# A hybrid decoder step: the next group's output projection and first norm ahead of the finished group's final norm and transposes

## The chip, the core and the metric

The kernel runs on one core of one Trainium2 chip. The metric is the device time of one execution in microseconds (us). Engines are named as in the profile: PE is TensorE, DVE is VectorE, ACT is ScalarE, POOL is GpSimd, and SP issues most of the transfers.

## The reference

One layer of a decoder with three parallel head groups, for a prompt of 2048 tokens and 8 sequences of 4 sampled tokens (32 in all), everything in float32, model width 1024:

```python
x = x + jnp.concatenate([o_a, o_b, o_c], axis=-1) @ p['w_out']
x = x + mem_attend(rmsnorm(x, p['norm_mem']), mem_k, mem_v, p['mem_wq'], p['mem_wo'])
f, ffn_buf = conv_ffn(rmsnorm(x, p['norm_ffn']), ffn_buf, p['ffn_w_in'], p['ffn_conv_w'],
                      p['ffn_conv_b'], p['ffn_w_out'])
x = x + f
```

`o_a` comes from a gated delta rule (6 heads), `o_b` from differential attention (4 heads), `o_c` from RWKV-7 (6 heads). `conv_ffn` splits `h @ w_in` into a gate and a value of 2816 columns each, takes the gate through a causal convolution of width 3 along the tokens, and multiplies silu(gate) by the value before the second product. Behind the layer stands a final RMSNorm; all states and caches are outputs too.

## The kernel before

The change lies in the last part of the program, which I call the dense part. It takes the 2080 tokens in five groups of 384, 416, 416, 416 and 448 (`GROUPS`; the last holds the sampled tokens), numbered 0 to 4 (`c`). The residual stream of a group lies transposed in `f_xT`, channels by tokens, in 8 blocks of 128 channels.

The function `feed_lanes` has a list `plan` of items, which is run through once per group, and a generator for each engine that does its share of each item in this order:

- `op` 0 to 7: the output projection, one block of 128 channels each. PE multiplies a block of `w_out` with `f_h` (here the mixed heads, loaded from `o_t`) and adds the token rows `f_xs` through an identity; ACT copies the result to `f_xT` and squares it, POOL sums the squares.
- `ns` 0: a matmul with ones sums over channels; ACT makes the reciprocal root (`f_rstd`), DVE writes the normed stream to `f_h`.
- `wq` 0 to 3, then for each of four quarters of the group `sc` (scores against the memory), `nrm` (softmax), `tp` (transposes), `pv`; then `wo` 0 to 7 and `ns` 1.
- `fg` f and `fv` f for f from 0 to 21: gate and value blocks. ACT copies the gate and runs the sigmoid of the gate before it (`gate`, three activations), DVE does the convolution of this one (`conv`) and the product of the one before (`product`). `fo` 0 to 7 comes behind f = 8, `fo` 8 to 15 behind f = 15, `fo` 16 to 23 at the end; DVE adds each to `f_xT`.
- `ns` 2: the final norm, in place in `f_xT`; `ft` 0 to 4: transposes back to token rows (8 a quarter), evicted by ACT to `res` (two slots), stored by SP.
- `gap` items hold nothing but two special cases; they take a place in the order.

A block of `op`, `wq`, `fg`, `fv` or `fo` is 14 or 16 matmul records in the profile (8 more small ones in an `op`), one of `wo` is 8. Two banks of PSUM take turns. Weights come through a ring of four tiles that SP fills in the order of the blocks. SP loads the next group's `f_h` at `gap` 9, behind `fo` 23 (`inputs`), once the recurrences have stored the tokens that it needs.

Into this run two recurrences of 13 tiles with 128 tokens each (`gdn_lanes`, called D here, and `rwkv_lanes`, called R), on six other banks of PSUM. A tile has 24 or 25 slots: pre, proj or n, mid, flip, A, Ak or X0, RV, five pairs Y and W (a triangular inverse), KS, SA and OD for each half, post and back. Group 0 has four tiles, groups 1 to 3 have three each, group 4 has none; in group 4 the memory attention of the sampled tokens (`memory_lanes`) and closing transposes (`closing_lanes`) are fed in instead. Each slot has work on several engines that depends on the slots before it.

Nothing decides the order at run time. Every lane has a list of places, numbers in which the whole part is the group and the fraction is how far along the group's list; `merge` sorts all lanes by place and writes each engine's instructions in that order, and each engine runs its instructions strictly in it. The recurrence slots of group c lie evenly in c to c + 0.92 (`spread`).

```python
places += [c + 0.92 * (k + 0.5) / n for k in range(n)]
```

Lines of the profile that the text names: L3493 matmuls of `op`, `wq`, `fg`, `fv`; L3498 token rows; L3506 `ns`; L3514 `sc`; L3542 `wo`; L3551 `fo`; L3561 `ft`; L3646 their evictions; L3669 norms on DVE; L3680 to L3715 convolution and product; L3751 the additions; L3772 the sums of squares. Of the recurrences: L2625, L2628 and L2636 are R's flip, L3045 and L3052 D's, L2518 is X0 (and part of RV), L3109 and L2717 are the back transposes of D and R, L2830 the scans at the start of R's mid, L3120 and L2728 activations of D and R, L3175 and L2795 their products and sums on DVE.

Of the kernel before, what the change touches and what calls it, by code (L numbers as in the profile page):

```python
# [14 lines left out]
P = 128  # L15
# [3323 lines left out]
def feed_lanes(nc, st, pr, C):  # L3339
# [20 lines left out]

    h = st.sb("f_h", [P, KD, GM])
    xT = st.sb("f_xT", [P, KD, GM])
    W = st.sb("f_W", [P, RING, KD, P])
# [25 lines left out]
    units = []  # L3389
    for c in range(NCH):  # L3390
        for kind, j in plan:
            if kind in ("sc", "tp"):
                units += [(kind, c, 2 * j + x) for x in range(2)]
            elif kind == "ft":
                if j < len(sub(c)):
                    units += [(kind, c, 2 * j + x) for x in range(2)]
            elif kind not in ("gap", "nrm"):
                units.append((kind, c, j))
    number = {u: n for n, u in enumerate(units)}
# [15 lines left out]
    def sp_lane(sp):  # L3415
# [34 lines left out]
        inputs(0)  # L3450
        for c in range(NCH):
            for kind, j in plan:
                if (kind, c, j) in w_number:
                    done = w_number[(kind, c, j)]
                    weights(done + RING)
                if kind == "op" and j < 7:
                    rows_of(c, j + 1)
                if kind == "gap" and j == 9 and c + 1 < NCH:
                    inputs(c + 1)
                if kind == "ft" and j < len(sub(c)):  # L3460
                    at, n = sub(c)[j]
                    E.wait(sp, "ftk", c, 2 * j + 1)
                    dst = pr.y_p[GROUP_AT[c] + at:GROUP_AT[c] + at + n, :] if n > NS else pr.y_s
                    sp.dma_start(dst, res[0:n, j % 2, :]).then_inc(stored[j % 2], 16)
                yield
        for s in range(2):
# [13 lines left out]
    def pe_lane(pe):  # L3480
        def step(c, kind, j):
# [71 lines left out]
            if kind == "ft" and j < len(sub(c)):  # L3553
                at, n = sub(c)[j]
                for x in range(2):
                    u = (kind, c, 2 * j + x)
                    free(pe, u)
                    if j == 0:
                        E.wait(pe, "yT", c, 4 * x + 3)
                    for k in range(4):  # L3560
                        mm = pe.transpose(bank(u)[0:n, k * P:(k + 1) * P], xT[:, 4 * x + k, at:at + n], pr.ident[:, :])  # L3561
                    mm.then_inc(E.sem[kind], 1)

        for c in range(NCH):
            for kind, j in plan:
                step(c, kind, j)
                yield

    def act_lane(act):
        def square(c, w, m):  # L3570
            G = GROUPS[c]
            n = 8 * w + m
            if m == 0:
                if w or c:
                    E.wait(act, "ns", c, w - 1)
                act.activation(acc[:, 0:G], xT[:, m, 0:G], ACT.Square).then_inc(E.sem["sq"], 1)
                return
            if m > 2:
                E.wait(act, "add", c, 7 * w + m - 3)
            act.activation(sq[:, m % 2, 0:G], xT[:, m, 0:G], ACT.Square).then_inc(E.sem["sq"], 1)  # L3580

        def step(c, kind, j):
            u, G = (kind, c, j), GROUPS[c]
            if kind == "op":
                E.wait(act, "op", c, j)
                act.activation(xT[:, j, 0:G], bank(u)[:, 0:G], ACT.Copy).then_inc(E.sem["opk"], 1)
# [71 lines left out]

        for c in range(NCH):
            for kind, j in plan:  # L3660
                step(c, kind, j)
                yield

    def dve_lane(dve):
        def normed(c, w, gains, dst, name, base):
            G = GROUPS[c]
            E.wait(dve, "rstd", c, w)
# [49 lines left out]
        def step(c, kind, j):  # L3717
# [26 lines left out]
            if kind in ("wo", "fo"):  # L3744
                E.wait(dve, kind, c, j)
                m = j % 8
                if kind == "fo":
                    E.wait(dve, "wok", c, m)
                    if j >= 8:
                        E.wait(dve, "fok", c, j - 8)  # L3750
                dve.tensor_tensor(xT[:, m, 0:G], xT[:, m, 0:G], bank(u)[:, 0:G], ALU.add).then_inc(E.sem[kind + "k"], 1)  # L3751
            if kind == "fv":
# [7 lines left out]
        dve.wait_ge(cleared, 1)  # L3760
        for c in range(NCH):
            for kind, j in plan:
                step(c, kind, j)
                yield

    def pool_lane(pool):
        def add(c, w, m):
            if m:
                E.wait(pool, "sq", c, 8 * w + m)
                if m > 1:  # L3770
                    E.wait(pool, "add", c, 7 * w + m - 2)
                pool.tensor_tensor(acc[:, 0:GROUPS[c]], acc[:, 0:GROUPS[c]], sq[:, m % 2, 0:GROUPS[c]], ALU.add).then_inc(E.sem["add"], 1)  # L3772

        for c in range(NCH):
            for kind, j in plan:
                if kind == "op":
                    add(c, 0, j)
                if kind == "wo":
                    add(c, 1, j)
                if kind == "fo" and j >= 16:  # L3780
                    add(c, 2, j - 16)
                yield

# [204 lines left out]
def build(nc, ins, outs, upto=99):  # L3988
# [11 lines left out]
    with Stage(nc) as st:  # L4000
# [22 lines left out]
        with Stage(nc) as ds:  # L4023
# [131 lines left out]
            with Stage(nc) as ms:  # L4155
# [131 lines left out]
                with Stage(nc) as ls:  # L4287
# [13 lines left out]
                    with Shared(ls, ()) as second:  # L4301
# [16 lines left out]
                                            (outs[17][0].rearrange("b j c -> (b j) c"), f_rows[2:, :])])  # L4318
                    f_at = [(n + 0.5) / len(F_.plan) for n in range(F_.slots)]
# [12 lines left out]
                    q_at = F_.plan.index(("gap", 1)) / len(F_.plan)  # L4332
                    o_at = F_.plan.index(("gap", 5)) / len(F_.plan)
                    in_last = lambda item, by: NCH - 1 + (F_.plan.index(item) + by) / len(F_.plan)
                    z_at = [in_last(("fg", 1 + n // 2), 0.7 + n % 2) for n in range(len(z_jobs))]
                    z_at += [in_last(("fg", max(f + 2, 13)), 0.8 + 0.01 * f) if f + 2 < FB else
                             in_last(("fo", 16), 0.8 + f - FB) for f in range(FB)]
                    z_at += [in_last(("fo", 20), 0.8)]
                    m_at = [NCH - 1 + 0.01] + [NCH - 1 + q_at + (o_at - q_at) * n / L_ for L_ in [M_.slots] for n in range(L_ - 1)]
                    with nc.Block() as block:  # L4340
# [79 lines left out]
```

## Time and profile before

| | |
|---|---|
| three runs | 5814.06 us median, 5811.03 to 5820.93 |
| profiled execution | 5813.6 us, span 5811.9 us |
| PE busy | 5255.0 us, 90% of the span |
| DVE, ACT, POOL busy | 40%, 26%, 12% |
| mean granted clock of PE | 0.926 of full |

Busy time of PE counts matmuls at either clock; a pause of PE costs its length and may be followed by a stretch at half the clock. The dense part starts at about 2243 us of the span; the boundaries between its groups lie near 3011, 3728, 4441 and 5154 us.

### The profile page before, as it was taken

To read this page: it belongs to the slowest core of one execution; us is meant where nothing else is said; L and a number is where in the kernel's file an instruction comes from. 1 tells how busy PE (TensorE), PEld (TensorE's weight loads), DVE (VectorE), ACT (ScalarE), POOL (GpSimd) and SP (SyncE) were. 2 spreads that over 40 slices of the span, in tenths; PEclk is the share of its full clock that TensorE was granted. 3 is DMA by queue.
4 is the path that set the end of the run, shared out by engine and by line. 5 is a ranking of instruction groups with operands and counts; after the bars stand their busy time and mean duration, and the time that the engine had idled before them with its cause. 6 is when DMAs were issued, how large, how long until landed. Compare 5 with 4: busy or idle time off the path is not lost.

```text
span 5811.9 us, 91907 instructions
## 1 busy us (share of the span) xinstructions
PE 5255.0 (90%) x35274; PEld 3277.1 (56%) x35274; DVE 2329.3 (40%) x5433; ACT 1498.6 (26%) x3423; POOL 717.5 (12%) x935
## 2 busy tenths in 40 slices
PE   8989899996788667899989999999999899988998
PEld 5644445554556455666656555565555655656454
DVE  1156665553445423453434433343433534221322
ACT  3234543332222201221222221222212222112112
POOL 0012221111323201100101101011001110000000
PEclk9989999998989767799998999999999899997999
DMA  3110111104878523022231222312223122241232
GB/s 99 48 31 31 33 34 35 35 31 147 246 229 252 147 40 94 25 84 74 83 88 46 78 76 84 98 46 80 76 84 105 35 84 75 73 135 55 81 89 72
DMA packets 747337, 487.66 MB, mean 84 GB/s; under 512 B 78191, under 2 KB 728431, under 8 KB 746868
## 3 DMA queue, kind: packets, MB, share of 16 engines
q1 hardware_dynamic: 674134, 384.95, 23.2%
q10 hardware_dynamic: 60480, 63.27, 3.4%
q0 software_dynamic: 12288, 33.57, 1.9%
q8 instruction: 281, 4.60, 0.3%
q14 instruction: 154, 1.26, 0.1%
HBM read 432.57 MB, written 49.09 MB: 83 GB/s over the span
## 4 chain that ended last, share of the span: by engine, by line
PE 54%; DVE 4%; ACT 1%; issue 1%; DMA 1%; POOL 1%; SPq 0%; DVEq 0%; ACTq 0%; POOLq 0%
PE s_f_b L3493 27%; PE s_f_b L3551 11%; PE s_f_b L3542 2%; PE s_bank L2523 2%; PE s_bank L2530 2%; PE s_bank L2529 1%; DVE s_r_o L2795 1%; PE s_f_b L3532 1%; PE s_f_b L3498 1%; PE s_f_b L3514 0%; PE s_bank L2711 0%; PE s_bank L2666 0%; PE s_bank L3873 0%; PE s_bank L2708 0%; PE s_bank L3104 0%
## 5 line engine op out<-in xcount | busy, mean ns | idle before, releaser
L3493 PE MATMUL s_f_b<-s_f_h,s_f_W 128*128 128x416 f32 (+2 forms) x4480 | 1648.5, 523 | 26.3 <-DMA s_f_h<-o_t 17.1
L3493 PEld LDWEIGHTS s_f_b<-s_f_h,s_f_W 128*128 128x128 f32 x4480 | 845.2, 193 | 704.8 <-issue 585.8
L3551 PE MATMUL s_f_b<-s_f_a,s_f_W 128*128 128x416 f32 (+2 forms) x1760 | 640.0, 520 | 0.1
L539 PE MATMUL s_p_acc<-s_hT,s_p_W 128*128 128x416 f32 x1600 | 625.4, 538 | 6.8 <-DMA s_p_W<-in_w_in_dram 6.8
L3551 PEld LDWEIGHTS s_f_b<-s_f_a,s_f_W 128*128 128x128 f32 x1760 | 330.8, 191 | 266.2 <-issue 221.4
L539 PEld LDWEIGHTS s_p_acc<-s_hT,s_p_W 128*128 128x128 f32 x1600 | 299.4, 196 | 285.8 <-issue 269.3
L3751 DVE TENSOR_TENSOR s_f_xT<-s_f_xT,s_f_b 128x416 f32<-128x416 f32 (+2 forms) x160 | 93.7, 587 | 596.3 <-PE s_f_b L3551 531.4
L928 ACT ACTIVATE s_prob<-s_s_ps,s_ntop 128x512 f32<-128x512 f32 (+3 forms) x320 | 196.7, 620 | 369.1 <-DVE s_ntop L979 368.9
L3772 POOL TENSOR_TENSOR s_f_ex<-s_f_ex,s_f_mix 128x416 f32<-128x416 f32 (+2 forms) x105 | 112.2, 1069 | 1363.5 <-ACT s_f_mix L3580 1363.0
L3623 ACT ACTIVATE s_f_raw<-s_f_b 128x416 f32<-128x416 f32 (+2 forms) x110 | 56.9, 518 | 771.5 <-PE s_f_b L3493 771.5
L976 DVE TENSOR_REDUCE s_ntop<-s_s_ps 128x2 f32<-128x1024 f32 (+3 forms) x160 | 169.9, 1062 | 64.2 <-PE s_s_ps L876 61.7
L1213 PE MATMUL s_tp<-s_ident,s_K 128*128 128x128 f32 x1024 | 158.7, 303 | 33.2 <-DMA s_K<-in_cache_diff_k_dram 21.0
L3633 ACT ACTIVATE s_f_val<-s_f_b 128x416 f32<-128x416 f32 (+2 forms) x110 | 56.9, 517 | 461.6 <-PE s_f_b L3493 457.5
L1187 POOL DMA_DIRECT2D s_V<-in_cache_diff_v_dram x256 | 139.3, 544 | 274.1 <-issue 271.1
L876 PE MATMUL s_s_ps<-s_kT,s_qT 32*128 32x512 f32 (+3 forms) x640 | 163.2, 587 | 0.0
L1213 PEld LDWEIGHTS s_tp<-s_ident,s_K 128*128 128x128 f32 x1024 | 126.0, 155 | 53.3 <-issue 40.1
L1056 POOL TENSOR_SCALAR s_prob<-s_prob,s_alpha 128x512 f32<-128x512 f32 (+3 forms) x160 | 103.6, 663 | 275.3 <-DVE s_alpha L1006 272.5
L3542 PE MATMUL s_f_b<-s_f_a,s_f_W 128*128 128x416 f32 (+2 forms) x320 | 127.0, 551 | 0.9 <-DVE s_f_a L3742 0.9
L3580 ACT ACTIVATE s_f_mix<-s_f_xT 128x416 f32<-128x416 f32 (+2 forms) x105 | 57.7, 551 | 271.7 <-DVE s_f_xT L3751 270.6
L3236 DVE TENSOR_TENSOR s_g_sq<-s_g_sq,s_bank 128x384 f32<-128x384 f32 x52 | 28.8, 554 | 246.0 <-PE s_bank L2530 246.0
L1401 DVE COPY s_kT<-s_tp 128x512 f32<-128x512 f32 x128 | 88.2, 689 | 90.2 <-PE s_tp L1213 89.3
L886 PEld LDWEIGHTS s_tp<-s_ident,s_prob 128*128 128x128 f32 x544 | 67.6, 142 | 95.5 <-DVE s_prob L1014 51.1
(787 smaller groups left out, 7905.9 us busy)
## 6 DMA issues: line engine op xcount, KB each, us to landing
s_f_W<-in_ffn_w_in_dram SPq DMA_DIRECT2D x220, 512.0 KB, 3.8
s_K<-in_cache_diff_k_dram SPq DMA_DIRECT2D x384, 128.0 KB, 3.3
s_f_W<-in_ffn_w_out_dram SPq DMA_DIRECT2D x80, 448.0 KB, 3.8
s_V<-in_cache_diff_v_dram POOLq DMA_DIRECT2D x256, 128.0 KB, 3.8
s_V<-in_cache_diff_v_dram ACTq DMA_DIRECT2D x192, 128.0 KB, 3.7
cols_t<-s_p_out ACTq DMA_DIRECT2D x100, 208.0 KB, 1.9
s_f_W<-in_w_out_dram SPq DMA_DIRECT2D x40, 512.0 KB, 4.6
s_f_W<-in_ffn_w_out_dram SPq DMA_DIRECT2D x40, 512.0 KB, 4.1
```

The lines of the kernel that those rows point to most:

```text
L539: mm = pe.matmul(self.acc[n % 2][:, 0:CH], self.W[:, u, k, :], self.hT[:, k, c * CH:(c + 1) * CH], start=(k == 0), stop=(k == KD - 1))
L876: mm = pe.matmul(s_ps[hh][:, m, 0:wd], qT[r:r + 32, b, i * P:(i + 1) * P], kT[r:r + 32, b, 512 * c:512 * c + wd], start=True, stop=True)
L928: e = act.activation(prob[:, slot(n, c), r, 0:wd], s_ps[hh][:, m, 0:wd], ACT.Exp, scale=scale, bias=ntop[:, u, c, r:r + 1], accum_out=den[ ...
L976: dve.tensor_reduce(ntop[:, u, c, 2 * hh:2 * hh + 2], s_ps[hh][:, :, 0:wd], AX.X, ALU.max)\
L1187: pool.dma_start(V_[:, g % VG, i, :], vp[page_of(pool, g, i)].rearrange("a p h d -> p (a h d)"))\
L1213: mm = pe.transpose(dst[:, i, :], K[:, g % KG, i, h * P:(h + 1) * P], pr.ident[:, :])
L2523: mm = pe.matmul(self.view(bank)[r, h, :], self.AM[b % 2][r, h, :], self.X[r, h, :], start=True, stop=True)
L2530: mm = pe.matmul(self.view(bank_xt)[r, h, :], self.Y[r, h, :], self.XT[r, h, :], start=True, stop=True)
L3493: mm = pe.matmul(bank(u)[:, 0:G], w[:, k, :], h[:, k, 0:G], start=(k == 0), stop=(k == KD - 1 and kind != "op"))
L3542: mm = pe.matmul(bank(u)[:, 0:G], w[:, k, :], qT[:, k, 0:G], start=(k == 0), stop=(k == MH - 1))
L3551: mm = pe.matmul(bank(u)[:, 0:G], w[:, k, :], a[:, f % NA, 0:G], start=(k == 0), stop=(k == len(part) - 1))
L3772: pool.tensor_tensor(acc[:, 0:GROUPS[c]], acc[:, 0:GROUPS[c]], sq[:, m % 2, 0:GROUPS[c]], ALU.add).then_inc(E.sem["add"], 1)
```

## The change

The items are put into one list `order` of tuples (kind, group, number), made of one segment per group. The first segment starts with its own `op` and `ns` 0. Every segment but the last then ends with `op` 0 to 5 of the next group, its own `ns` 2, `op` 6 and 7 and `ns` 0 of the next group, and its own `ft`. The residual tile is doubled (`xT_of(c)`), the sums of the first norm use the other half of `f_ex`, `res` moves to the end of the tile `f_a`. SP loads the next group's `f_h` at `fo` 16. The recurrence slots are spread over 0.80 of a segment. The load of the memory keys and values in group 4 keeps its place at the head of that group's list, which now begins with `wq` 0.

```diff
-    plan = [("op", m) for m in range(8)] + [("gap", 0), ("ns", 0)] + [("wq", j) for j in range(4)] + [("gap", 1)]
+    plan = [("wq", j) for j in range(4)] + [("gap", 1)]
...
-    plan += [("gap", 7), ("gap", 8)] + [("fo", m) for m in range(16, 24)] + [("gap", 9), ("ns", 2), ("gap", 10)]
-    plan += [("ft", i) for i in range(5)] + [("gap", 11)]
-    L.plan, L.slots = plan, len(plan) * NCH
+    plan += [("gap", 7), ("gap", 8)] + [("fo", m) for m in range(16, 24)]
+
+    opened = lambda c: [("op", c, m) for m in range(8)]
+    closed = lambda c: [("ft", c, i) for i in range(5)] + [("gap", c, 11)]
+
+    def segment(c):
+        first = opened(0) + [("gap", 0, 0), ("ns", 0, 0)] if c == 0 else []
+        items = first + [(kind, c, j) for kind, j in plan]
+        if c == NCH - 1:
+            return items + [("gap", c, 9), ("ns", c, 2), ("gap", c, 10)] + closed(c)
+        return items + opened(c + 1)[:6] + [("ns", c, 2)] + opened(c + 1)[6:] + [("ns", c + 1, 0), ("gap", c, 10)] + closed(c)
+
+    segments = [segment(c) for c in range(NCH)]
+    order = [item for s in segments for item in s]
...
+    L.places = [c + (n + 0.5) / len(s) for c, s in enumerate(segments) for n in range(len(s))]
...
-    xT = st.sb("f_xT", [P, KD, GM])
+    xTs = st.sb("f_xT", [P, 2, KD, GM])
+    xT_of = lambda c: xTs[:, c % 2, :, :]
...
-    res = flat[0:Q, 0:2048].rearrange("p (u d) -> p u d", u=2)
+    res = flat[0:Q, NA * GM - 2048:NA * GM].rearrange("p (u d) -> p u d", u=2)
...
-    sq, acc = mix, ex[:, 0, :]
+    sq, sums = mix, lambda w: ex[:, 1 if w == 0 else 0, :]
...
-                if kind == "gap" and j == 9 and c + 1 < NCH:
-                    inputs(c + 1)
+            if kind == "fo" and j == 16 and c + 1 < NCH:
+                inputs(c + 1)
...
+            if m == 1 and w == 0 and c:
+                E.wait(act, "add", c - 1, 20)
...
+                if j == 0 and c:
+                    E.wait(act, "yT", c - 1, 7)
...
-                if c and j == 0:
-                    for s in range(2):
-                        act.wait_ge(stored[s], 16 * 2 * c)
                 E.wait(act, "wq", c, j)
...
+                if c and j == 0:
+                    for s in range(2):
+                        act.wait_ge(stored[s], 16 * 2 * c)
...
-                            places += [c + 0.92 * (k + 0.5) / n for k in range(n)]
+                            places += [c + 0.80 * (k + 0.5) / n for k in range(n)]
...
-                    m_at = [NCH - 1 + 0.01] + [NCH - 1 + q_at + (o_at - q_at) * n / L_ for L_ in [M_.slots] for n in range(L_ - 1)]
+                    m_at = [NCH - 1 + 0.001] + [q_at + (o_at - q_at) * n / L_ for L_ in [M_.slots] for n in range(L_ - 1)]
```

## Rows read from the trace of the kernel before

**Rows 1.** The page's first line.

```profile
span 5811.9 us, 91907 instructions
```

**Rows 2.** Table of stretches, three boundaries: busy us of PE, PEld, DVE, ACT, POOL; clock, DMA.

```profile
3003.10:3019.00 15.90, 7.71 (x35) 5.18 (x35) 5.12 (x11) 5.81 (x11) 1.95 (x2) 0.68 0.49 157
...
3718.90:3736.30 17.40, 7.77 (x34) 5.29 (x34) 5.45 (x11) 5.83 (x11) 2.01 (x2) 0.71 0.47 145
...
5145.70:5163.20 17.50, 7.79 (x35) 5.35 (x35) 5.18 (x9) 5.90 (x11) 1.06 (x1) 0.71 0.50 159
```

**Rows 3.** Timeline of PE, second boundary: start, us, instructions [idle before, ended by].

```profile
3721.31 0.94 PE L3506 MATMUL s_f_b<-s_f_ex,s_ones 128*128 128x416 f32 x2 [2.45 <-issue]
...
3728.24 4.63 PE L3561 MATMUL s_f_b<-s_ident,s_f_xT 128*104 128x128 f32 x20 [1.18 <-DVE s_f_xT L3669]
...
3736.34 1.23 PE L3493 MATMUL s_f_b<-s_f_h,s_f_W 128*128 128x416 f32 x2 [1.14 <-issue]
```

**Rows 4.** Timeline of PE, start of group 4.

```profile
5189.58 1.47 PE L3498 MATMUL s_f_b<-s_ident,s_f_xs 104*128 104x104 f32 x10 [3.62 <-DMA s_f_xs<-in_x_sample_dram]
...
5200.05 6.28 PE L3493 MATMUL s_f_b<-s_f_h,s_f_W 128*128 128x448 f32 x16
...
5232.24 1.86 PE L3506 MATMUL s_f_b<-s_f_ex,s_ones 128*128 128x448 f32 x2 [2.45 <-POOL s_f_ex L3772]
5236.34 4.07 PE L3493 MATMUL s_f_b<-s_f_h,s_f_W 128*128 128x448 f32 x5 [2.24 <-DVE s_f_h L3669]
```

**Rows 5.** Waits of PE in group 2: who, for whom, total us, times, longest.

```profile
PE s_bank L2717 <- DVE s_r_o L2795: 9.9, 2, 5.0
PE s_bank L2625 <- DVE s_r_ksq L2795: 3.4, 1, 3.4
...
PE s_f_b L3506 <- POOL s_f_ex L3772: 2.1, 2, 1.3
```

**Rows 6.** Timelines of PE and DVE, end of the second tile in group 0.

```profile
2541.11 15.75 PE L3493 MATMUL s_f_b<-s_f_h,s_f_W 128*128 128x384 f32 x48
...
2549.14 0.56 DVE L3175 TENSOR_TENSOR s_g_o<-s_g_o,s_g_oss 128x384 f32<-128x384 f32 x1 [5.17 <-ACT s_g_oss L3120]
...
2560.92 0.90 PE L2717 MATMUL s_bank<-s_ident,s_r_o 128*128 128x128 f32 x3 [3.73 <-DVE s_r_o L2795]
```

**Rows 7.** Timelines in group 2: mid to flip of the second tile; one convolution and product.

```profile
3919.27 2.11 DVE L2830 TENSOR_TENSOR_SCAN s_r_G<-s_scan,s_r_sig 128x128 f32<-128x128 f32 x3
...
3925.54 1.44 PE L2625 MATMUL s_bank<-s_ones_half,s_r_ksq 128*128 128x2 f32 x6 [3.38 <-DVE s_r_ksq L2795]
...
3929.60 0.90 PE L2636 MATMUL s_bank<-s_ident,s_r_Kt 128*128 128x128 f32 x3 [0.68 <-DVE s_r_bs L2859]
...
4079.74 0.15 DVE L3680 COPY s_f_raw<-s_f_halo 128x2 f32<-128x2 f32 x1
...
4082.82 0.59 DVE L3715 TENSOR_TENSOR s_f_a<-s_f_mix,s_f_val 128x416 f32<-128x416 f32 x1
```

**Rows 8.** Timeline of PE in group 0, attention part: end of flip, start of X0.

```profile
2428.77 1.44 PE L3052 MATMUL s_bank<-s_incl,s_g_gB 64*64 64x64 f32 x21
...
2440.57 1.55 PE L2518 MATMUL s_bank<-s_eye,s_g_E 64*64 64x64 f32 x24 [6.44 <-DVE s_g_E L3175]
```

**Rows 9.** Timelines of PE and DVE in group 2: two FFN blocks, post and back.

```profile
4142.42 11.34 PE L3493 MATMUL s_f_b<-s_f_h,s_f_W 128*128 128x416 f32 x32
...
4150.88 0.56 DVE L3175 TENSOR_TENSOR s_g_o<-s_g_o,s_g_oss 128x384 f32<-128x384 f32 x1 [6.62 <-ACT s_g_oss L3120]
...
4159.03 0.90 PE L2717 MATMUL s_bank<-s_ident,s_r_o 128*128 128x128 f32 x3 [4.95 <-DVE s_r_o L2795]
```

**Rows 10.** Waits of PE in group 0.

```profile
PE s_bank L2717 <- DVE s_r_o L2795: 20.1, 4, 6.0
PE s_f_b L3493 <- DMA s_f_h<-o_t: 17.1, 1, 17.1
```

**Rows 11.** Timeline of PE, one `sc` of group 1.

```profile
3116.38 1.97 PE L3514 MATMUL s_f_b<-s_mK_T,s_f_a 128*104 128x256 f32 x8
```

More of the change, by code:

```diff
@@ L3356, in feed_lanes @@
             plan += [("fo", m + (f > 8) * 8) for m in range(8)]
[L3357 to L3359 removed]
+    plan += [("gap", 7), ("gap", 8)] + [("fo", m) for m in range(16, 24)]
[9 more added lines that the diff above has]
+    order = [item for s in segments for item in s]
+    L.segments, L.slots = segments, len(order)
+    L.place = lambda kind, j, by=0.5: NCH - 1 + (segments[-1].index((kind, NCH - 1, j)) + by) / len(segments[-1])
+    L.places = [c + (n + 0.5) / len(s) for c, s in enumerate(segments) for n in range(len(s))]
     h = st.sb("f_h", [P, KD, GM])
[L3362 removed]
+    xTs = st.sb("f_xT", [P, 2, KD, GM])
+    xT_of = lambda c: xTs[:, c % 2, :, :]
     W = st.sb("f_W", [P, RING, KD, P])
@@ L3389, in feed_lanes @@
     units = []
-    for c in range(NCH):
-        for kind, j in plan:
-            if kind in ("sc", "tp"):
-                units += [(kind, c, 2 * j + x) for x in range(2)]
[L3394 to L3398, printed above, removed]
+    for kind, c, j in order:
+        if kind in ("sc", "tp"):
+            units += [(kind, c, 2 * j + x) for x in range(2)]
+        elif kind == "ft":
+            if j < len(sub(c)):
+                units += [(kind, c, 2 * j + x) for x in range(2)]
+        elif kind not in ("gap", "nrm"):
+            units.append((kind, c, j))
     number = {u: n for n, u in enumerate(units)}
@@ L3450, in sp_lane @@
         inputs(0)
[L3451 to L3457, printed above, removed]
-                if kind == "gap" and j == 9 and c + 1 < NCH:
-                    inputs(c + 1)
[L3460 to L3465, printed above, removed]
+        for kind, c, j in order:
+            if (kind, c, j) in w_number:
+                done = w_number[(kind, c, j)]
+                weights(done + RING)
+            if kind == "op" and j < 7:
+                rows_of(c, j + 1)
+            if kind == "fo" and j == 16 and c + 1 < NCH:
+                inputs(c + 1)
+            if kind == "ft" and j < len(sub(c)):
+                at, n = sub(c)[j]
+                E.wait(sp, "ftk", c, 2 * j + 1)
+                dst = pr.y_p[GROUP_AT[c] + at:GROUP_AT[c] + at + n, :] if n > NS else pr.y_s
+                sp.dma_start(dst, res[0:n, j % 2, :]).then_inc(stored[j % 2], 16)
+            yield
         for s in range(2):
@@ L3505, in step @@
                 free(pe, u)
-                pe.matmul(bank(u)[:, 0:G], pr.ones[:, :], acc[:, 0:G], start=True, stop=True).then_inc(E.sem[kind], 1)
+                pe.matmul(bank(u)[:, 0:G], pr.ones[:, :], sums(j)[:, 0:G], start=True, stop=True).then_inc(E.sem[kind], 1)
             if kind == "sc":
@@ L3560, in step @@
                     for k in range(4):
-                        mm = pe.transpose(bank(u)[0:n, k * P:(k + 1) * P], xT[:, 4 * x + k, at:at + n], pr.ident[:, :])
+                        mm = pe.transpose(bank(u)[0:n, k * P:(k + 1) * P], xT_of(c)[:, 4 * x + k, at:at + n], pr.ident[:, :])
                     mm.then_inc(E.sem[kind], 1)
[L3564 to L3567, printed above, removed]
+        for kind, c, j in order:
+            step(c, kind, j)
+            yield
     def act_lane(act):
         def square(c, w, m):
-            G = GROUPS[c]
+            G, xT = GROUPS[c], xT_of(c)
             n = 8 * w + m
             if m == 0:
-                if w or c:
+                if w:
                     E.wait(act, "ns", c, w - 1)
-                act.activation(acc[:, 0:G], xT[:, m, 0:G], ACT.Square).then_inc(E.sem["sq"], 1)
+                act.activation(sums(w)[:, 0:G], xT[:, m, 0:G], ACT.Square).then_inc(E.sem["sq"], 1)
                 return
+            if m == 1 and w == 0 and c:
+                E.wait(act, "add", c - 1, 20)
             if m > 2:
@@ L3657, in gate @@
             act.activation(e, e, ACT.Exp, scale=-1.0).then_inc(E.sem["sig"], 1)
[L3659 to L3662, printed above, removed]
+        for kind, c, j in order:
+            step(c, kind, j)
+            yield
     def dve_lane(dve):
         def normed(c, w, gains, dst, name, base):
-            G = GROUPS[c]
+            G, xT = GROUPS[c], xT_of(c)
             E.wait(dve, "rstd", c, w)
@@ L3750, in step @@
                         E.wait(dve, "fok", c, j - 8)
-                dve.tensor_tensor(xT[:, m, 0:G], xT[:, m, 0:G], bank(u)[:, 0:G], ALU.add).then_inc(E.sem[kind + "k"], 1)
+                x = xT_of(c)[:, m, 0:G]
+                dve.tensor_tensor(x, x, bank(u)[:, 0:G], ALU.add).then_inc(E.sem[kind + "k"], 1)
             if kind == "fv":
@@ L3760, in dve_lane @@
         dve.wait_ge(cleared, 1)
[L3761 to L3764, printed above, removed]
+        for kind, c, j in order:
+            step(c, kind, j)
+            yield
     def pool_lane(pool):
@@ L3771, in add @@
                     E.wait(pool, "add", c, 7 * w + m - 2)
[L3772 to L3782, printed above, removed]
+                acc = sums(w)[:, 0:GROUPS[c]]
+                pool.tensor_tensor(acc, acc, sq[:, m % 2, 0:GROUPS[c]], ALU.add).then_inc(E.sem["add"], 1)
+        for kind, c, j in order:
+            if kind == "op":
+                add(c, 0, j)
+            if kind == "wo":
+                add(c, 1, j)
+            if kind == "fo" and j >= 16:
+                add(c, 2, j - 16)
+            yield
     L.E, L.qT, L.samp = E, qT, samp
@@ L4318, in build @@
                                             (outs[17][0].rearrange("b j c -> (b j) c"), f_rows[2:, :])])
-                    f_at = [(n + 0.5) / len(F_.plan) for n in range(F_.slots)]
+                    f_at = F_.places
                     def spread(lane):
@@ L4331, in build @@
                     d_at, r_at = spread(D_), spread(R_)
[L4332 to L4338, printed above, removed]
-                    m_at = [NCH - 1 + 0.01] + [NCH - 1 + q_at + (o_at - q_at) * n / L_ for L_ in [M_.slots] for n in range(L_ - 1)]
+                    q_at, o_at = F_.place("gap", 1, 0), F_.place("gap", 5, 0)
+                    z_at = [F_.place("fg", 1 + n // 2, 0.7 + n % 2) for n in range(len(z_jobs))]
+                    z_at += [F_.place("fg", max(f + 2, 13), 0.8 + 0.01 * f) if f + 2 < FB else
+                             F_.place("fo", 16, 0.8 + f - FB) for f in range(FB)]
+                    z_at += [F_.place("fo", 20, 0.8)]
+                    m_at = [NCH - 1 + 0.001] + [q_at + (o_at - q_at) * n / L_ for L_ in [M_.slots] for n in range(L_ - 1)]
                     with nc.Block() as block:
```

4 lines of the change are left out of this document (2 added, 2 removed).

## Prediction

> **What bounds the kernel now.** I read the page first: one core, a span of 5811.9 us [rows 1], with 1.7 us around it in the profiled run of 5813.6. Then the table of stretches, cut at the ends of the token groups, the timeline of TensorE (PE) inside those stretches, and the table of waits of one group. From 2243 us to the end runs the dense part: five token groups, with 13 recurrence tiles (D for the gated delta rule, R for RWKV) fed in between. PE takes its work in order, so a group costs its matmuls plus the time in which the next one waits, plus what a lower clock costs after a pause.
>
> Each group ends in a pause: 15.9 us between the last block of `fo` and the first of `op` at the first boundary, 17.4 to 17.6 at the other three, with PE busy for less than half of it and a mean clock of 0.68 to 0.71 of full [rows 2]. The reader sees why in the timeline: the last addition's square and sum (2.45 us), the norm's matmul, the norm itself, 32 transposes with their evictions and stores, all in a row; `op` 0 waits behind and starts at the lower level, 0.6 us a matmul [rows 3] instead of 0.35 [rows 9]. The last boundary costs more, because no recurrence is left to fill in: `op` 2 waits 3.62 us for rows of x, the norm ahead of `wq` waits 2.45 and 2.24 us, and `wq` 0 runs at 0.81 us a matmul against 0.39 [rows 4].
>
> Inside a group PE waits for the recurrences. In a middle group the `back` transposes wait 9.9 us in two of three tiles, `flip` 3.4 [rows 5]. A wait is what is left of a chain on VectorE (DVE), ScalarE and POOL once the dense blocks between two recurrence slots are used up. Which blocks these are is set by the order alone.
>
> **The boundary, part by part.** Moved: the 8 blocks of `op` with their copies, squares and POOL adds, their weights and x rows on the SP queue, and the first norm; they go ahead of the finished group's norm and transposes. The second residual buffer and the other square sum only make that legal. Matmuls, bytes and instruction counts stay.
>
> Before, beyond blocks and recurrence work: the pauses 15.9 + 17.4 + 2 x 17.5 = 68.3 [rows 2]; four starts at the lower clock, an estimate of 1.7 each from about 7 matmuls at 0.26 more [rows 3, 9], 6.8; at three boundaries the norm ahead of `wq` with 0.8 of wait (2.1 in two waits, the longer 1.3 [rows 5]) and 0.94 of matmul [rows 3], 5.2; at the last 3.62, the block behind it at the lower clock 1.6, from the end of `op` 7 (5232.2 less its wait, 5229.8) to `wq` 0 at 5236.3 6.5, and 5 matmuls of `wq` 0 at 0.42 more = 2.1 [rows 4], 13.8. Together 94.1 us.
>
> After, at each boundary: the final norm's matmul 0.94, between `op` 5 and 6, its other steps hidden by `op` 0 to 5 and by `op` 6 and 7 (over 5.6 us a block [rows 9]); then `op` 7's copy, square and add, 2.45 with nothing in between [rows 4]; the first norm's matmul 0.94; 32 transposes. 28 of them took 8.1 us with the waits for stores, and 20 alone 4.63 [rows 3], so 32 cost 7.4 (the rate of the 20) to 9.2 (that of the 28); I take 8.0, as all their data is ready. The first norm's DVE work lies beside them. One start at the lower clock, 1.7. Sum 14.0, four times 56. The boundary gains 38 (33 to 41).
>
> The pause repeats at every group on the engine that ought to be full. The Trainium skill, "Perfetto Trace Analysis", section "Optimization Strategy", says that such repeated bubbles can mean too little memory for the next tile to be allocated. By that the second buffer would take the whole 94 away; by the rows it takes 38, since the transposes and their stores stay in PE's order.
>
> SP: the load of the next group's `h` moves from behind `fo` 23 to `fo` 16. SP waits there for the recurrence's last store, then goes on to the weights of `fo` 21; 8 blocks of 5 us lie ahead of `op` 0, so I cost it at nothing. Uncovered, such a load cost 17.1 once [rows 10]. The memory K and V loads now go out at `wq` 0, behind the x rows, which removes the 3.62.
>
> **What the moved fraction costs.** Because `h` is needed earlier, the recurrence slots are spread over 0.80 of a group's list instead of 0.92. I wrote both orders out from the lists. In groups 1 to 3 all slots now lie between `wq` 0 and `fo` 16: 15 long blocks (8 `op`, 7 `fo`) no longer lie among them. Tile by tile, per group:
>
> Third tile, `back`. Order after: OD1, `fg` 21, post D, `fv` 21, post R, back. Group 0 has the same today with a third block, `fg` 4: 48 matmuls in 15.75 us, then a wait of 3.73. ScalarE's norm step of D queues behind `fg`'s gate (DVE goes on at 2549.1), then DVE's convolution and product, then R's post until 2560.9 [rows 6]. Without that third block 3.73 + 5.25 = 9.0, less 0.4 because a block here is 5.67 [rows 9]: 8.5 (7.5 to 9.5). Today this wait is absent, three `fo` blocks cover it: R's two waits in rows 5 belong to the other tiles.
>
> Third tile, `flip`. Order after: `fg` 11, mid, `fv` 11, flip. From the first scan to flip's first matmul DVE needs 6.3, to its last transposes 10.3, with one addition of 0.6 between [rows 7]. Now a convolution and product, 3.7 [rows 7], stand in its place, so 13.4. Less `fv` 11 (5.67) and 1.7 of own matmuls: 6.0 (4, the convolution alone, to 8). Today nothing, as two blocks lie there.
>
> First tile, start. Order after: flip, `sc` 0, A, Ak, X0, in the attention part where a block is 2 us [rows 11]; before, flip to X0 lay among `op` 5 to 7. The chain over POOL took 10.4 in group 0, of which PE sat idle 6.44 with no block between [rows 8]. With `sc` 0 and a faster clock for its own matmuls 5.5, and 2 for small waits at flip, Y1 and tp: 7.5 (3 to 10).
>
> First tile, `back`. Order after: `wo` 1, post, `wo` 2, back. From DVE's resumption to `back` 8.15 [rows 9], before it an addition and two D steps of some 0.57 and ScalarE's two small ones, 2.35 (an estimate): 10.5. One `wo` (half of 5.67) and back's D half cover 3.3; 7.2 against 5.0 [rows 5]: 2.2 (0 to 3).
>
> Second tile, `back`: 10.5 less one `fg` and 0.5 is 4.3 against 4.95 [rows 9]: -0.6. Its start: flip has one `wo` less, some 3 us more, while X0 and the second norm come to lie behind long blocks and lose as much: 0. Small waits that go: -0.6.
>
> Sum 23. Each new pause of over 5 us (three a group) leaves a stretch at the lower clock, 1.7 each: 5. So 28 to 29 a group, 86 for three. Group 0 keeps its `op` blocks: of its four `back` waits (20.1 together [rows 10]) one gains a long block and goes, the third tile's flip gains a convolution: about -5 (-10 to 0).
>
> 5813.6 - 38 + 86 - 5 = 5856.6, **5857 us**, 0.7% slower; the median shown is 5814.1.
>
> **Rivals.** *The squeeze is hidden and only the boundary counts.* For: most recurrence slots wait nowhere today [rows 5], and 20 to 22 FFN block pairs remain. Against: the same order waits already in group 0 [rows 6, 8]. It decides below 14 us lost per group; with none, 5814 - 38 = 5776. The Trainium skill, "TensorE: Matmul & The Clock Gate", section "Loop structure matters more than you think", calls good a loop in which the next tile's matmuls follow at once; by that rule this rival is right. The trace bears it out for the pause, not for what the recurrences lose. Chance 0.14.
>
> *The waits come only at the third tile.* The attention part would have waited for its own softmax anyway, so X0 costs nothing: (8.5 + 6.0) x 3 - 5 - 38 = 0, 5814. Chance 0.10.
>
> *The boundary gives half*, because 32 transposes wait for stores longer or `h` comes late: 5876. Chance 0.04.
>
> **How the numbers follow.** The forecast has 0.72. All lower bounds together (15 a group, -10, 41) give 5808, all upper ones (40 a group, 0, 33) 5901. The range reaches to the break-even and a little into the faster case: 5800 to 5900, leaving out about 0.13 below and 0.06 above. Some 0.2% (12 us) is what a measurement of this kernel can tell from no change. Faster 0.15, the same 0.11, slower 0.74.
>
> **What the profile after would show.** From `fo` 23 to `op` 0 no wait; between `op` 7 and `wq` 0 some 11.5 us with 2.45 of wait; no wait for x_sample. Per middle group `back` (the RWKV transposes) waits three times instead of twice, about 20 us instead of 9.9, the longest 8 to 9 just ahead of `fo` 16; `flip` waits three to four times its 3.4, and X0 some 5 in the attention part. The dense stretch from `wq` 0 to `fo` 23 gets longer by more than the boundary gives back. I would be wrong if the last tile's `back` waits under 3 us, or if X0 in the attention part shows under 2.

## The result, and the profile after

The changed kernel takes 5853.05 us (median of 4 runs, 5829.21 to 5861.24) against 5815.82 for the kernel before beside it: a ratio of 1.0056 (95% interval 1.0043 to 1.0069), 37 us slower. Run again unaltered among the experiments it gave 5838.74 us and 1.0038 (1.0028 to 1.0047). Forecast were 5857 and slower. For the repeat 5853 (5845 to 5857) had been expected, which missed. The profiled run was the quickest of the first four (5829.21 us), so the rows below show 16 us of the loss (spans 5811.9 and 5827.6); the repeat's profile is 11 us longer, 8 of them ahead of the dense part and 3 in group 4, and no trace shows where the runs above 5850 lose the rest.

The page after begins:

```profile
span 5827.6 us, 91911 instructions
```

The timeline of PE at the second boundary, which answers to [rows 2, 3]:

```profile
3717.68 5.75 PE L3506 MATMUL s_f_b<-s_f_h,s_f_W 128*128 128x416 f32 x16
...
3724.14 5.77 PE L3506 MATMUL s_f_b<-s_f_h,s_f_W 128*128 128x416 f32 x16
...
3730.62 5.77 PE L3506 MATMUL s_f_b<-s_f_h,s_f_W 128*128 128x416 f32 x16
...
3756.55 0.88 PE L3519 MATMUL s_f_b<-s_f_ex,s_ones 128*128 128x416 f32 x2
...
3772.91 1.76 PE L3519 MATMUL s_f_b<-s_f_ex,s_ones 128*128 128x416 f32 x2 [2.33 <-POOL s_f_ex L3788]
3774.46 4.64 PE L3574 MATMUL s_f_b<-s_ident,s_f_xT 128*104 128x128 f32 x24
3781.19 1.13 PE L3574 MATMUL s_f_b<-s_ident,s_f_xT 128*104 128x128 f32 x8 [2.09 <-ACT s_f_a L3662]
3782.75 13.11 PE L3506 MATMUL s_f_b<-s_f_h,s_f_W 128*128 128x416 f32 x32 [0.43 <-issue]
```

`op` 0 follows the last `fo` with no wait; the final norm's matmul (3756.55) lies between `op` 5 and 6 and waits for nothing. Eight `op` blocks of 6.48 us (3724.14 to 3730.62) are 51.8 of the 65.1 us from 3717.68 to `wq` 0 at 3782.75: 13.2 us remain for both norms and the 32 transposes. The two `wq` blocks behind them take 13.11 us where two blocks took 11.34 [rows 9], so the start at the lower clock adds 1.8.

Waits of PE in group 2 after, which answer to [rows 5]:

```profile
PE s_bank L2717 <- DVE s_r_o L2795: 18.5, 3, 8.0
PE s_bank L2625 <- DVE s_r_ksq L2795: 5.7, 1, 5.7
PE s_bank L2518 <- DVE s_g_E L3175: 5.5, 1, 5.5
PE s_bank L2636 <- DVE s_r_bs L2859: 5.3, 3, 4.1
PE s_f_b L3537 <- DVE s_f_a L3753: 2.0, 3, 1.1
```

`back` waits three times instead of twice. Three lines of the same view of before that were not shown:

```profile
PE s_f_b L3524 <- DVE s_f_a L3738: 2.6, 2, 1.7
...
PE s_bank L2518 <- DVE s_g_E L3175: 2.2, 1, 2.2
...
PE s_bank L2636 <- DVE s_r_bs L2859: 0.9, 2, 0.7
```

The four waits of the recurrences sum to 35.0 us in the group, against 16.4 before (9.9 + 3.4 + 2.2 + 0.9). The attention's own transposes (L3524 before, L3537 after) wait 2.0 us in place of 2.6, so the waits of the recurrences come on top. The longest stands just ahead of `fo` 16, in the timeline of PE:

```profile
4386.37 11.44 PE L3506 MATMUL s_f_b<-s_f_h,s_f_W 128*128 128x416 f32 x32
4397.65 0.49 PE L3109 MATMUL s_bank<-s_ident,s_g_o 128*128 128x128 f32 x3
4406.19 0.90 PE L2717 MATMUL s_bank<-s_ident,s_r_o 128*128 128x128 f32 x3 [8.05 <-DVE s_r_o L2795]
4406.89 13.46 PE L3564 MATMUL s_f_b<-s_f_a,s_f_W 128*128 128x416 f32 x32
```

`fg` 21 and `fv` 21 run as one stretch, then PE sits still for R's post on DVE; the `fo` blocks that covered it before come behind.

### The profile page after: what moved, and what is told of

It reads as the page before. It is cut to its first block, busy times and chain, and to the rows that moved or that the text cites. A ratio compares the mean times of both kernels' runs of the same rounds, so it can differ in the third digit from the quotient of the medians.

```text
span 5827.6 us, 91911 instructions
## 1 busy us (share of the span) xinstructions
PE 5238.6 (90%) x35274; PEld 3264.3 (56%) x35274; DVE 2339.3 (40%) x5433; ACT 1494.5 (26%) x3423; POOL 716.6 (12%) x935
## 4 chain that ended last, share of the span: by engine, by line
PE 51%; DVE 6%; ACT 2%; issue 1%; DMA 1%; POOL 1%; SPq 0%; DVEq 0%; ACTq 0%; POOLq 0%
PE s_f_b L3506 25%; PE s_f_b L3564 11%; PE s_f_b L3555 2%; PE s_bank L2523 2%; PE s_bank L2530 2%; PE s_bank L2529 1%; DVE s_r_o L2795 1%; PE s_f_b L3545 1%; PE s_f_b L3511 1%; PE s_bank L2711 0%; PE s_bank L2666 0%; PE s_bank L3104 0%; PE s_bank L2708 0%; PE s_bank L3888 0%; PE s_bank L3101 0%
## 5 line engine op out<-in xcount | busy, mean ns | idle before, releaser
L1342 ACT ACTIVATE s_kT<-s_tp 128x512 f32<-128x512 f32 x128 | 75.8, 592 | 171.3 <-PE s_tp L1213 164.3
```

## The experiments

All ratios are to the kernel before, run beside each. In the names of labels, "before" and "after" say whose order at the boundary a kernel has. None leaves out work.

**e1_squeeze: the squeeze alone, in the kernel before.**

```diff
-places += [c + 0.92 * (k + 0.5) / n for k in range(n)]
+at, room = (10 / 129, 101.6 / 129) if c else (0, 0.85)
+places += [c + at + room * (k + 0.5) / n for k in range(n)]
```

> The kernel before with its own order of boundaries; only the recurrence slots of groups 1 to 3 are squeezed to the stretch from wq 0 to fo 16, which puts them among exactly the blocks among which the change puts them (group 0 over 0.85 of its list, as far as the change has it). Theory (the squeeze is what costs, and the boundary gives 38 us back): 5814 + 3 x 28 - 5 = 5893, between 5880 and 5905, with the same waits as the changed kernel: back of the third tile about 8 us ahead of fo 16, flip of the third tile about 5, X0 about 5 in the attention part, three times each. Rival 1 (the new order at the boundary is itself worth nothing, and the squeeze costs just the 39 us seen): about 5853. Rival 2 (the squeeze is hidden, and something at the boundary costs): about 5814.

Measured 5897.98 us, ratio 1.0140 (1.0126 to 1.0155): 82 us slower by the ratio and 80 by the medians, where 81 was the forecast's sum for the groups (86 - 5). Its waits in group 2:

```profile
PE s_bank L2717 <- DVE s_r_o L2795: 18.5, 3, 8.0
PE s_bank L2625 <- DVE s_r_ksq L2795: 5.7, 1, 5.7
PE s_bank L2518 <- DVE s_g_E L3175: 5.5, 1, 5.5
PE s_bank L2636 <- DVE s_r_bs L2859: 5.3, 3, 4.1
```

The same to a tenth as in the changed kernel: in groups 1 to 3 both have each slot between the same two blocks. So the slots' places make these waits, and the order at the boundary has no part in them. In group 0 the two kernels differ: e1's third `back` there waits 5.27 us, the changed kernel's 0.57.

From e1 to the changed kernel the ratio falls to 1.0056 / 1.0140 = 0.992, or 0.990 with the repeat, which is 49 to 59 us. Not all of it is the boundary. Tables of stretches (busy us of PE, PEld, DVE, ACT, POOL; clock, DMA): from `fo` 23 to the first `sc` at the second and at the last boundary, group 0 from its first token rows to `fo` 23, and group 2 from its first `sc` to that of group 3. First e1, then the changed kernel, then the last two stretches of the kernel before:

```profile
3740.10:3851.10 111.00, 96.34 (x370) 57.52 (x370) 23.62 (x59) 30.26 (x59) 10.29 (x10) 0.91 0.34 93
5228.40:5346.50 118.10, 100.57 (x317) 56.02 (x318) 10.03 (x17) 18.79 (x34) 8.97 (x8) 0.88 0.45 134
2254.60:3001.40 746.80, 692.43 (x6097) 470.17 (x6095) 321.41 (x749) 173.03 (x385) 86.48 (x87) 0.94 0.25 70
3851.10:4595.20 744.10, 687.59 (x4997) 430.64 (x4995) 280.27 (x635) 162.56 (x347) 73.20 (x72) 0.94 0.26 73
```
```profile
3717.80:3815.90 98.10, 92.63 (x370) 55.09 (x368) 23.63 (x59) 30.02 (x59) 10.28 (x10) 0.97 0.32 90
5178.70:5279.30 100.60, 93.56 (x317) 52.40 (x316) 10.04 (x17) 18.26 (x34) 8.96 (x8) 0.97 0.47 140
2252.80:2990.00 737.20, 688.47 (x6098) 468.61 (x6097) 322.09 (x749) 173.19 (x385) 86.38 (x87) 0.95 0.26 73
3815.90:4546.40 730.50, 683.14 (x5000) 428.21 (x4996) 280.33 (x635) 162.25 (x347) 73.06 (x72) 0.95 0.26 75
```
```profile
2251.10:3003.00 751.90, 703.27 (x6097) 477.55 (x6095) 315.98 (x749) 174.49 (x385) 84.95 (x87) 0.93 0.25 70
3835.50:4549.00 713.50, 678.35 (x4998) 425.52 (x4996) 278.76 (x635) 162.64 (x347) 73.66 (x73) 0.96 0.27 77
```

The profiled spans of e1 and the changed kernel differ by 66.7 us. The four boundaries make 54.8 of it (11.5, 12.9, 12.9 and 17.5) and group 0 makes 9.6, which is no part of the boundary. With group 0 taken off the medians too, they leave 39 to 49 for the boundary.

**e2_flow: the slots let back into fo, op and the transposes.**

```diff
+early = 0.20 if c else 0
-places += [c + 0.80 * (k + 0.5) / n for k in range(n)]
+places += [c - early + (0.80 + early) * (k + 0.5) / n for k in range(n)]
```

> The changed kernel, but the slots of groups 1 to 3 lie from 0.20 of a segment ahead of the group to 0.80 in it, so that fo 16 to 23, the next op and the transposes have recurrence work among them again. Theory (what costs is that blocks lie idle of slots): the squeeze's waits go, but the tiles now start at other places: the first tile's start (flip, X0) lies among fo and op and waits nowhere, the third tile's back waits about 4 with one block between, the second tile's start falls into the attention part and its flip and X0 wait 8 and 5 there. Per group 28 of waits against the 16 of the kernel before, so 5814 - 38 + 3 x 17 = 5827, 5800 to 5840. Rival (the order at the boundary costs, the slots do not): no better than the changed kernel, about 5850.

Measured 5809.31 us, 0.9987 (0.9978 to 0.9996): 29 to 44 us better than the changed kernel's two medians, inside the range, but not by the waits that were expected: in group 2 `flip` waits 2.6 us at its first matmul (8 expected) and X0 not at all (5), while the attention's transposes wait 7.6 at the longest, which I had not counted. That the sum came near is in part luck. Still three `back` waits a group (6.04, 4.95 and 4.94 in group 2): the even spread puts other heavy slots among the short blocks of the attention.

**e3_079: a hair less of spread.**

```diff
-places += [c + 0.80 * (k + 0.5) / n for k in range(n)]
+places += [c + 0.79 * (k + 0.5) / n for k in range(n)]
```

> The changed kernel with 0.79 in place of 0.80. By the two orders written out, this hair moves the third tile so that two long blocks (11.3 us) instead of one lie between mid and flip, and two instead of none between R's post and back; the first tile's post to back gets a second wo; the second tile's flip to X0 loses a long block. Theory (each wait is a chain of fixed length less the blocks that happen to lie between two slots): the third tile's 8.05 and 5.4 go to under 3 together, the first tile's back loses 2.5, X0 of the second tile gains 0 to 3; with the clock some 10 to 13 us a group, 5853 - 35 = 5820, 5810 to 5832. Rival (the waits come from VectorE having more to do in a shorter stretch, and a slot moved makes another one wait as long): about 5850.

Measured 5784.26 us, 0.9943 (0.9931 to 0.9955): faster than the kernel before. Its waits in group 2:

```profile
PE s_bank L2717 <- DVE s_r_o L2795: 8.6, 2, 4.5
PE s_bank L2518 <- DVE s_g_E L3175: 5.5, 1, 5.5
PE s_f_b L3506 <- DVE s_f_h L3684: 3.9, 2, 3.6
PE s_f_b L3537 <- DVE s_f_a L3753: 3.4, 3, 1.8
PE s_bank L2625 <- DVE s_r_ksq L2795: 3.3, 1, 3.3
PE s_bank L2636 <- DVE s_r_bs L2859: 2.7, 3, 1.4
```

The third `back` is gone, as the blocks written out said: with the same instructions in nearly the same stretch the recurrences' four waits go from 35.0 us down to 20.1. Part of that came back elsewhere: 3.6 us ahead of `fg` 0 for the normed stream, where the changed kernel waits for nothing, and 1.4 more at the attention's transposes. Of the 14.9 us, 10.9 stay as idle time saved between the first `sc` and `fo` 23 (41.9 to 31.0). The rival of a busy DVE, by which a moved slot makes another wait as long, falls, though not to nothing. From the first `sc` to `fo` 23 groups 1 to 3 take 15.1, 17.1 and 15.2 us less than in the changed kernel (forecast 10 to 13 each), and group 4 takes 10.8 more at a lower granted clock (last section). The profiled spans therefore differ by 36.1 us (5827.6 and 5791.5), close to the forecast 35 partly by luck. The medians differ by 54 to 69; the granted clocks (0.923 to 0.929 for the changed kernel, 0.929 to 0.934 here) go with that, but no trace shows where the other runs differ.

**e7_weighted: slots spread by time, with room where the chains are long.** In the changed kernel, with `us` holding a PE time per kind of block and `place_at` turning time into a place:

```diff
-places += [c + 0.80 * (k + 0.5) / n for k in range(n)]
+lo, hi = clock_at(c - 0.20 if c else 0.0), clock_at(c + 0.80)
+share = ([1, 1, 1.2, 2, 1.5, 2.2] if per == 24 else [1, 1, 1.2, 2, 1.2, 1.5, 1]) + [0.85] * 16 + [1, 2]
+mids = [sum(share[:k]) + share[k] - 0.5 for k in range(per)]
+mids = [(tile + m / sum(share)) / (t1 - t0) for tile in range(t1 - t0) for m in mids]
+places += [place_at(lo + (hi - lo) * m) for m in mids]
```

> The changed kernel with the slots of groups 1 to 3 from 0.20 of a segment ahead of the group to 0.80 in it, spread by the time of PE's blocks instead of by their count, with double room ahead of flip and back and one and a half ahead of Ak and X0. Theory (both halves hold: the boundary gives 38, and waits are chains less the blocks between): back waits under 2 us nearly everywhere except the first tile's in the attention part, flip and X0 none; of the kernel before's some 60 us of such waits in groups 1 to 3 and 30 in group 0 about 45 go too, but the memory attention loses cover by recurrence work, some 5 a group: 5814 - 38 - 45 + 15 = 5746, 5725 to 5785. Rival (waits are conserved, VectorE and POOL set the pace of a tile): 5800 to 5850.

Measured 5742.19 us, 0.9874 (0.9860 to 0.9888). The recurrences' waits have all but gone (`back` 4.8 us in the whole dense part), and a new one has come: PE, and DVE ahead of it.

```profile
3865.74 1.65 PE L3537 MATMUL s_f_b<-s_ident,s_f_a 104*128 104x104 f32 x8 [11.58 <-DVE s_f_a L3753]
```
```profile
3854.99 0.55 DVE L3175 TENSOR_TENSOR s_g_E<-s_g_o 128x384 f32<-128x384 f32 x1
...
3863.77 0.56 DVE L2795 TENSOR_TENSOR s_r_o<-s_r_o,s_r_gate 128x384 f32<-128x384 f32 x1
3864.25 0.17 DVE L3751 RECIPROCAL s_f_den<-s_f_den 104x4 f32<-104x4 f32 x1
3864.45 1.23 DVE L3753 TENSOR_TENSOR s_f_a<-s_f_a,s_f_den 104x1024 f32<-104x1024 f32 x1
```

The softmax of the last quarter waits on DVE behind the first tile's post, 9.3 us from 3854.99 to 3864.25.

**e6_flowtime: e7 without the unequal room** (all shares 1).

> e7 without the unequal room: the changed kernel, slots of groups 1 to 3 from 0.20 ahead to 0.80, evenly by the time of PE's blocks. Theory (a wait is a chain less the blocks between two slots; by the order written out one long block lies between R's post and back in most tiles and between mid and flip in three of six): back waits 4 to 5 in most tiles, flip 3 to 5: 25 to 40 more than e7, 5775, 5760 to 5790. Rival (the even spread by time is what made e7 quick, the unequal room does nothing): 5742.

Measured 5824.43 us, 1.0009 (0.9999 to 1.0019): 82 more than e7, twice what was expected. The unequal room is what made e7 quick; I had counted only groups 1 to 3. From the first `sc` to `fo` 23 these take 31 us more than in e7, as expected, and group 0 takes 44 more (676.0 against 631.8); a flip alone waits 7.1 there.

**e9_early36: e7 with 0.36 in place of 0.20, and 0.64 of 0.80.**

> e7 with the slots of groups 1 to 3 from 0.36 ahead to 0.64 (group 0's from 0 to 0.64), so that a tile's back and flip chains fall ahead of the memory attention and the attention has only the light slots from X0 to W3 among its blocks. Theory (the 11.6 us in front of the last quarter's transposes in e7 is the softmax queued on DVE behind the first tile's post): that wait goes in three groups, 5742 - 30 = 5712, 5700 to 5730; group 0's four tiles are packed closer and may give 5 to 10 back. Rival (the wait is the softmax's own chain and shows with any neighbours): 5742 or more.

Measured 5725.94 us, 0.9833 (0.9820 to 0.9847). Half of what was expected: in groups 1 to 3 no transposes of the attention wait over 2.5 us any more, but those at the boundary wait up to 9.7 us for ACT, and group 0 keeps attention waits of 10.2 and 7.9.

**e8_before_weighted: e7's spread over 0 to 0.92 in the kernel before.**

> The kernel before, its order of the boundary kept, with the slots spread by the time of PE's blocks and with the same double room as in e7, over 0 to 0.92 of each group's list. It parts the two things that e7 joins. Theory (the new order at the boundary is worth some 45 us by itself, as e1 against the changed kernel says, whatever the recurrences do): e7 + 45 = 5787, 5770 to 5800. Rival (with the recurrences well spread the pause at the boundary is time in which their chains catch up, so that the new order brings little): 5750.

Measured 5712.68 us, 0.9812 (0.9799 to 0.9826): better than e7 with the old boundary, below both expectations. Either the boundary is worth nothing here, or the two kernels differ in more than it; in e8 no post or `back` of groups 1 to 3 falls into the attention (the first of group 0 does, among the `wo`).

**e10_after_room and e11_before_room: the same rule of spreading in both orders.** The slots lie from each group's `op` 0 to `fo` 16, group 0's first tile with 1.16 shares:

```diff
+lo, hi = opens(c), clock_at(F_.at("fo", 16, c))
+room = [1.16, 0.96, 0.94, 0.94] if c == 0 else [1] * (t1 - t0)
```

> The changed kernel with the slots of each group between its own op 0 and fo 16, spread by the time of PE's blocks with the double room ahead of flip and back; in group 0 the first tile has 1.16 shares of the room, so that its post and back fall behind the memory attention. Theory (e8 was quick because no flip and no back chain fell into the attention part, and e7 slower because the first tile's post did, not because of the boundary; the order at the boundary is worth 40 to 50 us whatever the recurrences do): e11 less 40 to 50, about 5672, 5655 to 5690. Rival (with room for the recurrences the pause at the boundary costs nothing, since their chains and the clock take the same time elsewhere): the same as e11, 5705 to 5720.

> The kernel before, its order of the boundary kept, with the same slots between each group's op 0 and fo 16 by the same rule as e10, so that the two differ in the order at the boundary alone. Both theories: near e8 (5713), a few us more for 8 fo blocks left without slots: 5705 to 5730.

Measured 5715.93 us, 0.9814 (0.9801 to 0.9827) for e10, and 5711.62 us, 0.9822 (0.9809 to 0.9836) for e11: as the rival had it. But e10 shows a wait that e11 lacks, once in each group from 1 to 3:

```profile
3882.78 1.76 PE L3520 MATMUL s_f_b<-s_f_ex,s_ones 128*128 128x416 f32 x2 [9.37 <-POOL s_f_ex L3789]
```

In e10 the transposes take part in the spread and move the tiles, so that D's and R's post fall between `wo` 6 and `wo` 7, ahead of `ns` 1; in e11 they lie behind it.

**e12_after_same: e10 with the transposes and the final norm counted at zero time** (and 1.5 us more for the first norm, which stands for a `gap` of the old order). In the two traces each slot lies between the same two dense blocks as in e11, but for one pair of neighbours.

```diff
+moved = [("ns", 2), ("gap", 9), ("gap", 10), ("gap", 11)] + [("ft", i) for i in range(5)]
-total += us.get(kind, 0)
+total += 0 if (kind, j) in moved else us.get(kind, 0) + (1.5 if (kind, j) == ("ns", 0) and item > 0 else 0)
```

> The fair pair to e11, which e10 was not: there the transposes took part in the spread, the tiles came to lie elsewhere, and R's post fell ahead of ns 1 (a wait of 9.4 us on POOL, three times). Here the final norm and the transposes count for nothing in the spread, so that every recurrence slot lies between the same two dense blocks as in e11 (one neighbouring pair of slots excepted), and only the order at the boundary differs. Theory (the new order is worth its boundary whatever the recurrences do): the stretch from fo 23 to the first sc is 13.6 us shorter at three boundaries and 14.6 at the last (e10 against e11): 5712 - 55 = 5657; with the granted clock of group 4, which was lower in e10 and some others and cost up to 20 us there, 5650 to 5680. Rival (what the boundary gives is lost again in the groups or to the clock): 5700 to 5715.

Measured 5669.20 us, 0.9732 (0.9718 to 0.9745), the fastest of all: 0.9732 / 0.9822 = 0.991 of e11, which is 52 us; the medians differ by 42. Tables of stretches from `fo` 23 to the first `sc` at the second and the last boundary, and the 150 us behind the last (busy us of PE, PEld, DVE, ACT, POOL; clock, DMA), e11 and then e12:

```profile
3664.70:3790.00 125.30, 112.33 (x826) 71.83 (x826) 33.77 (x79) 34.38 (x68) 22.88 (x23) 0.90 0.35 97
5043.60:5160.30 116.70, 100.12 (x317) 55.40 (x317) 10.04 (x17) 18.75 (x34) 8.98 (x8) 0.88 0.46 135
5160.30:5310.30 150.00, 138.32 (x608) 101.54 (x607) 38.18 (x88) 32.84 (x85) 7.91 (x7) 0.81 0.21 62
```
```profile
3652.80:3764.00 111.20, 106.55 (x827) 68.44 (x825) 33.60 (x79) 34.08 (x68) 22.85 (x23) 0.98 0.35 95
5004.40:5106.50 102.10, 93.76 (x318) 52.62 (x316) 10.03 (x17) 18.40 (x34) 8.96 (x8) 0.97 0.47 138
5106.50:5256.50 150.00, 138.02 (x570) 108.30 (x569) 32.19 (x71) 30.50 (x78) 7.89 (x7) 0.72 0.19 55
```

The same work takes 14.1 and 14.6 us less at these two boundaries, and 10.7 and 11.5 at the other two: 50.9 together. Groups 0 to 3 differ by at most 3.4 us each. Group 4 takes 13.6 us more in e12 from its first `sc` to its last `fo`, so the profiled spans differ by 40.2. So the new order pays where the recurrences lose nothing by it.

## Why the prediction was right

All the signs named ahead came: no wait ahead of `op` 0, three `back` waits with the longest ahead of `fo` 16, `flip` and X0 in the attention part. The mechanism was right. Several sizes were off, and some of these misses cancel.

- *The boundary's price after*, 14.0 each: 15.0 at the second one, 13.2 and the 1.8 of the start at the lower clock. Its parts stand too: 2.33 of wait (2.45 forecast), 8.3 for the transposes with their stores, 3774.46 to 3782.75 (8.0).
- *The boundary's gain*, 38 (33 to 41): 54.8 by the spans of e1 and the changed kernel, 39 to 49 by their medians without group 0. But e1 has not quite my baseline: without slots behind `ns` 0 its norm ahead of `wq` waits 4.4 us against 2.1 [rows 5], and its first two `wq` blocks take 14.3 against 13.1 in the changed kernel. Without these 3.5 at three boundaries 44 are left by the spans and 29 to 39 by the medians, so 38 stands. The pair of e11 and e12 gives 50.9 at the boundaries, but e11 too waits longer there than the kernel before: PE is idle 13.0 us in its first row above, 10.5 in the same stretch before. The Trainium skill, "Perfetto Trace Analysis", section "Optimization Strategy", says that repeated bubbles can mean too little memory for the next tile; taken as the whole cause, as in the prediction, that would have removed all 94. At 15.0 a boundary some 60 stay, and no run has the second buffer without the new order.

  Timeline of PE in e1, second boundary:

```profile
3813.69 0.96 PE L3506 MATMUL s_f_b<-s_f_ex,s_ones 128*128 128x416 f32 x2 [2.33 <-POOL s_f_ex L3772]
3816.72 14.29 PE L3493 MATMUL s_f_b<-s_f_h,s_f_W 128*128 128x416 f32 x32 [2.06 <-DVE s_f_h L3669]
```

- *The load of h* cost nothing: no wait stands ahead of `op` 0. *The x_sample wait* went, but the fourth block of `wq` in group 4 waits for its weights instead:

```profile
5272.34 6.28 PE L3506 MATMUL s_f_b<-s_f_h,s_f_W 128*128 128x448 f32 x16 [1.46 <-DMA s_f_W<-in_mem_wq_dram]
```

  SP now issues ten loads of the memory's K and V ahead of these weights (5251.68 to 5260.30 in its timeline); that they cause the wait is argued, not tried.
- *Third tile*: `back` 8.05 (8.5 forecast), `flip` 5.4 in two waits, 1.25 and 4.13 (6.0). *First tile*: X0 5.45 (5.5), `back` 5.90 (7.2: 1.3 too much). *Second tile*: `back` 4.52 (4.3), `flip` 5.71 against 3.38 and X0's 2.2 gone, which cancel, as put.
- *A middle group*, 28 to 29: by the rows of group 2, e1 takes 30.6 us more than the kernel before, and 27.1 without the 3.5 above. But of these PE is idle for 19.1, where 23 of waits were forecast, and 8.0 are the same matmuls at a lower mean clock (0.94 and 0.96), where 5 were forecast. So the waits were put too high and the price of the clock too low, and the sum is near because the two cancel. Group 1 lost only 19.
- *Group 0*, -5 (-10 to 0): -14.7 in the changed kernel by the rows above (751.90 to 737.20). One `back` went, as forecast; D's `back` transposes of the first tile (3.78 to 0.95) and X0 of the second (6.44 to 2.26) wait less as well, which was not counted.
- *Sum*: from `fo` 23 of group 0 to that of group 3 e1 takes 2227.0 us against 2142.7, 84 more, or 74 without the 10 that lie at e1's boundaries (86 forecast). With 15 from group 0 and 44 from the boundary, that leaves 15; the profiled spans differ by 16. The medians say 22 to 37, the forecast 43. All three terms came out on the faster side by 6 to 12 us, so that 5853 lies 4 us from 5857 is in part luck.
- *Rivals*. "The squeeze is hidden" falls by e1. "Only at the third tile" falls by X0 of the first tile, which waits 5.45 in e1 and in the changed kernel and not at all before, while the attention's own waits hardly change. "The boundary gives half" falls by e1 and by e12.

The Trainium skill, "TensorE: Matmul & The Clock Gate", section "Loop structure matters more than you think", calls a loop good in which the next tile's matmuls follow immediately. The clock in the stretches of e11 and e12 agrees (0.90 and 0.98). Of the change as made it tells only one half: the order it favours was there, and the time was longer.

## What to carry to other kernels

A step that makes data due earlier takes room from the work that fills the gaps: write the merged order out, take each chain's length less the blocks between its two slots, and give places by time and chain length instead of evenly by count. For the five waits of the changed kernel that were written out, such sums were good to 0.1 to 1.3 us (in e2 they missed), and a place moved by a hundredth was worth more than the whole change. To compare two versions, hold every other place in the order: e8 against e7 and e10 against e11 seemed to say that the new boundary was worth nothing, and e12 shows 0.7 to 0.9%.

## What was not expected of the hardware

In the 150 us behind group 4's first `sc` all kernels run nearly the same order of instructions, with PE busy for 138 us in each. The granted clock there was 0.81 in six profiles, the kernel before, e1, e8, e11, e2 and the changed kernel among them, and 0.72 to 0.78 in the seven others, the changed kernel's repeat (0.78) and e12 (0.72) among them; all seven have the new order. Group 4, from its first token rows to the last matmul, took 648.5 us in e12 and 633.3 in the changed kernel with the same order, so some 15 us of e12's gain are lost there. All four profiles with the old order have 0.81 there, and only two of the nine with the new order, so the lower clock may be a price of the new order that e12's 42 us already hold. What sets the level in a stretch with the same waits stays open.
